# Retention's value and gate projections as seven block products per two tiles, with operations moved between the engines around them

## What was changed

A pair is two neighbouring tiles. Tiles 0 and 1 of each head are projected as before; tiles 2 to 15 in seven pairs. The tokens of the two tiles are the two rows of a block matrix, the halves of the 1024 features its columns; V's and the gate's weights are the four blocks of the other factor. Products r1 to r7 have four matmuls each. Four sums of the tokens (`rsum`) are made on GpSimd per pair, four differences of weights (`rweight`, 2048 columns in 16 bits) on VectorE per head. ScalarE copies r1 into bank 1 and r5 into SBUF (`p5r`), and VectorE adds twice. The gate function of the odd tile (r8) is placed behind the state's scaling in the order. The state's scaling goes from GpSimd to ScalarE; the norm's weight is multiplied into the output weights (`ro_scale`, four ScalarE operations per head) and no longer into the gate. Rotary: two parts in each odd step, keys a group further ahead than queries, two buffers in place of three. Squares of the next norm run in odd steps only. The banks 3, 4, 6 and 7 are handed around for everything but 0, 1, 5 (products) and 2 (output). Operands of 16 bits are fp16 in place of bf16 where products are made. The weight ring uses 10 of its 12 slots in this stage; two hold differences of weights.

```diff
@@ -534,29 +545,59 @@
         if l == 0 and gi == 3:
             yield ("used", ["sums"])
 
-    def rotary(n):
-        r = n + 6
-        if r < 4 * NR:
-            yield ("rotary", r // 4, r % 4)
-            if r % 16 == 15:
-                yield ("used", [("rq", r // 16), ("rk", r // 16)])
+    def rotary(G_, which):
+        if G_ < NR:
+            for part in (2 * which, 2 * which + 1):
+                yield ("rotary", G_, part)
+            if G_ % 4 == 3:
+                yield ("used", [("r" + "qk"[which], G_ // 4)])
 
     def before_retention(t):
         yield from np1.step()
-        if 8 <= t < 14:
-            yield from rotary(t - 14)
+        if t in (8, 10, 12):
+            yield from rotary((t - 8) // 4, int(t > 8))
+
+    def paired(n):
+        return n < NT and n % T >= 2
+
+    def token_pair(n, which):
+
+        if paired(n):
+            for k in which:
+                yield ("rsum", n, k)
 
     yield ("ffn", 0)
     yield from ffn(0, npf, before_retention, begun=(0,))
     yield ("retention",)
+    squares_now, scaled_soon = [], []
     for n in range(NT + 3):
-        if n >= NT - T + 4:
-            yield from npg.step()
+        hh, t = n // T, n % T
+        late = list(npg.step()) if n >= NT - T + 4 else []
+        squares_now += [s for s in late if s[0] == "ms"]
         if 1 <= n <= NT:
             yield ("ret_mix", n - 1)
+        if n < NT and t == 0:
+            yield ("ret_v", n)
+            yield ("ret_v", n + 1)
+        elif n < NT and t == 1:
+            yield ("ret_g", n - 1)
+            yield ("ret_g", n)
+            yield ("rweight", hh, 1)
+        elif n < NT and n % 2 == 0:
+            yield ("r1", n)
+            yield ("r5", n)
+        elif n < NT:
+            yield ("r7", n - 1)
+        if n % 2 == 1 or not paired(n):
+            for s in late:
+                if s[0] == "flip":
+                    yield s
         if n < NT:
-            yield ("ret_v", n)
             yield ("ret_qk", n)
+        if paired(n) and n % 2 == 0:
+            yield ("r2", n)
+        if 1 <= n <= NT and t != 0:
+            yield ("ret_state", n - 1)
         if np1.n < T + 3:
             yield from np1.step()
         if n == NT + 1:
...
@@ -564,20 +605,54 @@
                 yield from gate_up(1, npg, 0, 0, 0, ci, 0, begin=True)
         if 1 <= n <= NT:
             yield ("ret_norm", n - 1)
-            yield ("ret_turn", n - 1)
-        if n < NT:
-            yield ("ret_g", n)
-            if n % T == T - 1 and n < NT - 1:
-                yield ("used", [(nm, n // T, i) for nm in ("rv", "rg") for i in range(2)])
+        if scaled_soon:
+            yield scaled_soon.pop(0)
+        if paired(n) and n % 2 == 1:
+            yield ("r8", n - 1)
+        if n % 2 == 1 or n >= NT:
+            for s in squares_now:
+                yield s
+                scaled_soon.append(("scale",) + s[1:])
+            squares_now = []
+        if paired(n) and n % 2 == 0:
+            yield ("r6", n)
+            if t == T - 2:
+                yield ("used", [("rv", hh, i) for i in range(2)])
+            if t == 2:
+                yield ("rweight", hh, 3)
+        rotated = []
+        if n % 2 == 0:
+            yield from token_pair(n + 2, (0, 1))
+        else:
+            yield from token_pair(n + 1, (2,))
+            rotated += rotary(n // 4 + 1, 0) if n % 4 == 1 else rotary(n // 4 + 2, 1)
+        yield from rotated
+        if paired(n) and n % 2 == 1 and rotated:
+            yield ("r4", n - 1)
         if n >= 3:
             yield ("ret_out", n - 3, 0)
-        if n == NT + 1:
-            yield ("used", [(nm, NR // NG - 1, i) for nm in ("rv", "rg") for i in range(2)])
-        yield from rotary(n)
-        if n >= 3:
+            if paired(n) and n % 2 == 1 and not rotated:
+                yield ("r4", n - 1)
             yield ("ret_out", n - 3, 1)
             if (n - 3) % T == T - 1:
                 yield ("used", [("ro", (n - 3) // T, i) for i in range(2)])
+        if paired(n) and n % 2 == 0:
+            yield ("r3", n)
+            for s in late:
+                if s[0] == "flip":
+                    yield s
+        elif paired(n) and t == T - 1:
+            yield ("used", [("rg", hh, i) for i in range(2)])
+        if n % 2 == 0:
+            yield from token_pair(n + 2, (3,))
+        if n < NT and t == 0:
+            yield ("rweight", hh, 0)
+        if n < NT and t == 2:
+            yield ("rweight", hh, 2)
+            for i in range(2):
+                yield ("ro_scale", hh, i)
+
+    yield from (s for s in scaled_soon if s[2] < npg.n - 1)
 
     def final(t):
         yield ("final", t)
...
@@ -733,7 +811,10 @@
     even_up = xn[2][:].bitcast(F32)
 
     free_slots, free_tags = down_slots()
-    tags_before = {0: [("eo", 3)], 1: free_tags}
+    ret_free, ret_tags = ret_slots()
+    tags_before = {0: [("eo", 3)], 1: free_tags + ["ret sums"]}
+    rweight = [ring[:, s, :].bitcast(PROD) for s in ret_free] + [rweight.bitcast(PROD)]
+    p5r = junk[:].bitcast(F32)
 
...
         return (dsum_pool if b else dsum_dve), (dsum_pool if b else dsum_dve).at(l, gi, b, k)
+
+    def paired(n):
+        return n % T >= 2
+
+    def v_done(n):
+        return bk.freed("ret_v", n) if not paired(n) else bk.freed("r4", n - 1) if n % 2 else bk.freed("r2", n)
+
+    def gs_done(n):
+        return bk.freed("ret_g", n) if not paired(n) else (gs_ok, gs_ok.at(n)) if n % 2 else bk.freed("r3", n)
+
+    def ret_half(nm, hh, i):
+        return w_half((nm, hh, i)).bitcast(PROD)
+
+    def ret_pieces(hh):
+
+        b11, b21, b12, b22 = (ret_half(nm, hh, i) for nm in ("rv", "rg") for i in range(2))
+        t1, t2, t4 = (x.rearrange("p (k c) -> p k c", k=HALF) for x in rweight)
+        return b11, b21, b12, b22, t1, t2, t4
+
+    def ret_tokens(n, row):
+        return hn_of(0)[:, row * HALF:(row + 1) * HALF, n % T * 128:(n % T + 1) * 128]
 
     def down_sum(l, p, k, li):
         return sd[l][p // 2 % 2][k][:, li, (p % 2) * 128:(p % 2 + 1) * 128]
...
@@ -942,7 +1045,7 @@
 
         def bank_ret():
             rot["ret"] += 1
-            return (0, 1, 5)[(rot["ret"] - 1) % 3]
+            return (3, 4, 6, 7)[(rot["ret"] - 1) % 4]
 
         def project(out, lhs, rhs, use):
             n = len(lhs)
...
         for s in order:
             if s[0] in ("ffn", "recurrence", "retention"):
                 stage = s[0]
+                if stage == "retention":
+                    rot["pm"] = 3
             elif s[0] == "flip":
                 _, p, t = s
-                pt = bk.take(pe, {"even": bank8, "recurrence": bank7, "ffn": bank2, "retention": lambda: 6}[stage](), "flip", p, t)
+                pt = bk.take(pe, {"even": bank8, "recurrence": bank7, "ffn": bank2, "retention": bank_ret}[stage](), "flip", p, t)
                 pe.wait_ge(ident_ok, ident_ok.at())
                 pe.wait_ge(*xn_ready(p, t))
                 flip(pt[:, :].bitcast(BF16), xn[t % NXN][:], KD, ("flip", p, t))
...
@@ -1193,26 +1298,63 @@
                 hh, g = G_ // 4, G_ % 4
                 tag = ("r" + "qk"[part // 2], hh)
                 pe.wait_ge(*bk.freed("flip", RT, g * TPG + TPG - 1))
-                p = bk.take(pe, bank6() if stage == "ffn" else bank_ret(), "rotary", G_, part)
+                p = bk.take(pe, bank6() if stage == "ffn" else bank_ret() if part % 2 else 0, "rotary", G_, part)
                 pe.wait_ge(*w_at(tag))
-                w = w_cols(tag)[:, :, (part % 2) * 128:(part % 2 + 1) * 128]
-                project(p[:, 0:GS], [w[:, k, :] for k in range(KD)], hn_cols(g), ("rotary", G_, part))
+                w = w_cols(tag).bitcast(PROD)[:, :, (part % 2) * 128:(part % 2 + 1) * 128]
+                project(p[:, 0:GS], [w[:, k, :] for k in range(KD)], hn_cols(g, hn_of(0)), ("rotary", G_, part))
                 w_done[tag] = ("rotary", G_, part)
             elif s[0] in ("ret_v", "ret_g"):
                 n = s[1]
                 hh, t = n // T, n % T
                 nm = "rv" if s[0] == "ret_v" else "rg"
-                p = bk.take(pe, bank_ret(), s[0], n)
+                p = bk.take(pe, {("ret_v", 0): 0, ("ret_v", 1): 1, ("ret_g", 0): 5, ("ret_g", 1): 1}[s[0], t], s[0], n)
                 pe.wait_ge(*bk.freed("flip", RT, t))
                 for i in range(2):
                     pe.wait_ge(*w_at((nm, hh, i)))
                     w_done[(nm, hh, i)] = (s[0], n)
-                project(p[:, :], hn_rows(t), [w_half((nm, hh, k // 4))[:, k % 4, :] for k in range(KD)], (s[0], n))
+                project(p[:, :], hn_rows(t, hn_of(0)), [ret_half(nm, hh, k // 4)[:, k % 4, :] for k in range(KD)], (s[0], n))
+            elif s[0] in ("r1", "r2", "r3", "r4", "r5", "r6", "r7"):
+                n = s[1]
+                hh = n // T
+                b11, b21, b12, b22, t1, t2, t4 = ret_pieces(hh)
+                p = bk.take(pe, {"r1": 0, "r2": 0, "r5": 5, "r3": 5}.get(s[0], 1), *s)
+                if s[0] == "r1":
```

(210 more changed lines are left out.)

6 lines of the change are left out of this document (1 added, 5 removed).

## The computation

```python
hn = rmsnorm(h, norm_mix_w[1])
q, k, v, g = split(hn @ odd_w_in, [1024, 1024, 2048, 2048])    # 4 heads: q, k 256 wide; v, g 512 wide
qh, kh = rotary(q, pos), rotary(k, pos) * 256 ** -0.5
# chunks of 128 tokens, state of 256 x 512 per head
scores = einsum('bnihd,bnjhd->bnhij', qc, kc) * d_mat
o = scores @ vc + q_dec @ state
state = chunk_decay * state + k_dec.T @ vc
y = (o - mean(o)) * rsqrt(var(o) + EPS) * norm_w               # per head
h = h + (y * silu(g)) @ odd_w_out
```

## Baseline

| | |
|---|---|
| time, median of 3 | 1706.14 us |
| the profiled execution | 1705.09 us, span 1703.3 us |
| TensorE busy | 1655.6 us (97%), granted clock 0.994 to 0.995 on all cores |
| VectorE, ScalarE, GpSimd busy | 1146.4 (67%), 615.1 (36%), 709.8 us (42%) |
| chain that ended last | TensorE 91%, VectorE 4%, issue 2%, others 1% or less each |
| V copies (L1409) and gate functions (L1424) on ScalarE | 597 and 594 ns each |
| gate product with the norm's weight (L1891) and y product (L1886) on GpSimd | 1266 and 1271 ns each |
| VectorE addition of a bank and an SBUF tile into a bank (L1634, in the SwiGLU networks) | 699 ns each |

### Profiler output for the unedited kernel

The page is one execution under the profiler, slowest core; times in us unless marked ns, Lnnn a source line. Parts: engine busy times, 40 slices in busy tenths (PEclk is TensorE's granted clock), DMA queues, the critical chain, the costliest instruction groups (busy, mean ns, idle before and its releaser), DMA issues.

```text
span 1703.3 us, 28840 instructions; the slowest of 8 cores (1701.9 to 1703.3 us)
## 1 busy us (share of the span) xinstructions
PE 1655.6 (97%) x8380; PEld 778.1 (46%) x8380; DVE 1146.4 (67%) x2061; ACT 615.1 (36%) x1101; POOL 709.8 (42%) x860
## 2 busy tenths in 40 slices
PE   5898999999999999999999999999999999999998
PEld 2444455544444444444444444444444444444443
DVE  4655667576786787676666666666776757768658
ACT  4356777321433424322222222223342133333333
POOL 3313576500040040367677677777882002304002
PEclk9999999999999999999999999999999999999999
DMA  8722012132313323432224214115023123221304
GB/s 234 120 46 41 14 24 50 33 62 37 50 32 63 47 35 63 70 54 43 41 40 76 41 32 84 30 33 85 19 42 54 25 50 51 38 50 26 63 1 198
DMA packets 67285, 93.51 MB, mean 55 GB/s; under 512 B 46400, under 2 KB 46656, under 8 KB 67136
## 3 DMA queue, kind: packets, MB, share of 16 engines
q0 software_dynamic: 16704, 60.82, 21.8%
q1 hardware_dynamic: 50144, 30.76, 7.3%
q10 hardware_dynamic: 288, 0.10, 0.0%
HBM read 133.60 MB, written 8.39 MB: 83 GB/s over the span
## 4 chain that ended last, share of the span: by engine, by line
PE 91%; DVE 4%; issue 2%; ACT 1%; DMA 1%; POOL 1%; DVEq 0%; SPq 0%; POOLq 0%; ACTq 0%
PE pm L950 48%; PE pm L960 28%; PE pm L1171 9%; PE pm L1232 1%; PE pm L1237 1%; PE pm L955 1%; DVE h L1432 1%; PE pm L1228 1%; DMA h<-x 1%; DVE hnT L1464 0%; PE pm L1219 0%; DVE arena L1771 0%; ACT junk L1275 0%; DVE arena L1502 0%; DVE arena L1452 0%
## 5 line engine op out<-in xcount | busy, mean ns | idle before, releaser
L1432 DVE TENSOR_TENSOR h<-pm,h 128x512 f32<-128x512 f32 x416 | 282.1, 688 | 139.9 <-PE pm L950 125.0
L950 PE MATMUL pm<-hnT,wring 128*128 128x512 bf16 (+1 forms) x1408 | 325.1, 385 | 10.7 <-DVE hnT L1464 7.8
L950 PE MATMUL pm<-wring,arena 128*128 128x512 bf16 (+1 forms) x1408 | 330.0, 380 | 0.0
L1787 POOL DMA_DIRECT2D wring<-wtiles x116 | 64.7, 564 | 577.2 <-PE pm L960 411.6
L950 PE MATMUL pm<-wring,hnT 128*128 128x512 bf16 x1280 | 301.7, 381 | 0.0
L960 PE MATMUL pm<-hnT,wring 128*128 128x512 f16 x960 | 235.7, 379 | 2.6 <-DVE arena L1571 1.1
L950 PEld LDWEIGHTS pm<-hnT,wring 128*128 128x128 bf16 (+1 forms) x1408 | 137.6, 99 | 175.1 <-issue 20.2
L950 PEld LDWEIGHTS pm<-wring,arena 128*128 128x128 bf16 (+1 forms) x1408 | 136.8, 98 | 161.2 <-issue 0.5
L950 PEld LDWEIGHTS pm<-wring,hnT 128*128 128x128 bf16 x1280 | 122.4, 98 | 133.8 <-issue 1.6
L1634 DVE TENSOR_TENSOR pm<-pm,arena 128x512 f32<-128x512 f32 x80 | 55.9, 699 | 138.5 <-PE pm L960 138.5
L960 PEld LDWEIGHTS pm<-hnT,wring 128*128 128x128 f16 x960 | 93.2, 98 | 118.0 <-issue 7.6
(11 more groups left out here) (165 smaller groups left out, 2366.2 us busy)
## 6 DMA issues: line engine op xcount, KB each, us to landing
wring<-wtiles POOLq DMA_DIRECT2D x116, 512.0 KB, 7.2
h<-x SPq DMA_DIRECT2D x16, 512.0 KB, 9.0
out<-arena SPq DMA_DIRECT2D x16, 512.0 KB, 2.7
arena<-arena SPq DMA_TRANSPOSE x80, 2.4
xn<-positions SPq DMA_DIRECT2D x4, 256.0 KB, 4.0
arena<-ret_norm_w SPq DMA_DIRECT2D x4, 256.0 KB, 7.4
wring<-norm_final_w SPq DMA_DIRECT2D x1, 512.0 KB, 11.1
smask<-c_smask SPq DMA_DIRECT2D x1, 256.0 KB, 13.2
```

The costliest lines, as they stand in the source:

```text
L950: mm = eng.matmul(out, lhsT=lhs[i], rhs=rhs[i], start=i == 0, stop=i == n - 1)
L1432: bk.release(eng.tensor_tensor(out=hs, in0=bk.of(*use)[:, :], in1=hs, op=ALU.add), *use)
L1787: w_in[slot(tag)].mark(eng.dma_start(out=to, in_=dr["wtiles"][issued]), by=16)
```

## Timing with the edit

The edit cost 2.0% of the run time.

The changed kernel takes 1739.86 us (median of four runs, 1730.16 to 1750.14), 1.020 times the time before, with a 95% interval of 1.010 to 1.030. It is slower, where 1689 us was forecast.

A forecast was written before the change was run, and what follows sets the result against it. The prediction took TensorE to bound the retention stage: 1706.1 us minus 24.1 for matmuls removed, plus 3 for waits, 1.5 for weights and head changes and 2.5 for copies, gave 1689 us, range 1682 to 1699 us.

The forecast's parts named there:

- what a pair saves: Retention stage, V and gate: 7 products of 4 matmuls replace 32 matmuls per pair; 28 pairs, 112 matmuls at 0.215 us, 24.1 us.
- 3 us of waits for six pairs: Last tiles: VectorE about 11.8 and GpSimd 11.9 of 12.9 us busy per two steps, called tight; 3 us added.
- ScalarE takes the scalings over, which its idle time holds: Retention stage: ScalarE gets the two state scalings per pair that GpSimd gives up, 1.04 us each there; no charge added.
- The rival: Inside each of 28 pairs, product-copy-addition chain over two banks idles TensorE 1.2 us; 34 us back, 1716 us; slower: 0.07.
- the charges outside the loop: Weight differences on VectorE and later weight loads at three head changes, 1.5 us; copies that products wait for, 2.5 us.
- 1.1 us was estimated: GpSimd's four sums of 512 columns per pair: 1.1 us each, 4.4 us together, against 4.6 us of work given up.

## Afterwards

### Why the prediction was wrong

**Right: what a pair saves.** The forecast was 112 matmuls fewer at 0.215 us, 0.86 us per pair. The matmuls and transposes went from 8380 to 8268, and in heads 0 to 2 a pair went from 16.42 to 15.55 us, 0.87 us less.

**Wrong, the main cause: the last head was charged by busy time.** The prediction summed each engine's work for two late steps (VectorE 11.8, GpSimd 11.9 of 12.9 us), called it tight and charged 3 us of waits for six pairs. Measured, the last head cost 22.9 us between its tiles 52 and 63: a lead of 9.4 us on the kernel before became a lag of 13.5 us. The late pairs formed a loop between the queues of ScalarE, TensorE and GpSimd. The pair from tile 58 to tile 60 took 21.0 us in place of 14.0 us before, with VectorE busy 11.8, GpSimd 12.4 and ScalarE 9.1 of the 21.0 us: none of them was full, and still TensorE had to wait. Its scores-times-V matmuls (`ret_mix`) waited for the copy of the odd tile's V; on ScalarE that copy stood behind the norm of y of the even tile, the gate function and the two squares of the next norm (2.3 us); this norm of y waited for GpSimd's root; the root stood behind three sums of tokens (3.7 us); and these stood behind GpSimd's work on the odd tile before, which had itself waited for that tile's V copy and matmuls. From the y norm of tile 52 to that of tile 63 the kernel before took 87.9 us and the changed one 110.8 us, where 5 us less were due.

The Trainium skill, "TensorE: Matmul & The Clock Gate", section "Architectural detail: the array is 16× 32×32, not 1× 128×128", calls the queues of ScalarE, VectorE and GpSimd strict FIFO. The trace agrees: the V copy, whose product was done at about 1239.7 us, started at 1245.25 us, behind four operations listed ahead of it.

The runs bear the cause out. With the squares put behind the V copy the kernel's shortest run took 1716.3 us, against 1730.2 us with them ahead. With the sums of tokens of the six late pairs left out the shortest run took 1714.5 us, and with both edits the kernel took 1705.0 us, no longer slower than before. With one of the four sums moved one step later, and nothing left out, it took 1723.6 us. With pairs in the first three heads only it took 1695.2 us, 10.6 us less than before: the gain is real, and the last head's pairs, with the squares paired as they need it, cost it and 24 us more.

**Wrong: ScalarE was dismissed by its idle time.** "ScalarE takes the scalings over, which its idle time holds" was true of its time, and it was the queue in which TensorE's next operand stood. The squares could not simply go back to one per step: in the pairs the gate's partial result (`p5r`) lives in the same SBUF buffer (`junk`) that the squares write, from the copy of r5 until the gate function of the odd tile. So both squares of a pair fall into the gap right behind that function, which is right ahead of the V copy.

**The rival named the right kind of fault, in the wrong place.** It was a chain inside each pair (product, copy, product, addition), at 1.2 us for all 28 pairs. In heads 0 to 2 that chain costs next to nothing: a pair saves its full 0.87 us. The large waits fell on the six late pairs alone, up to 6.0 us each, and they were for one copy that stood behind other work.

**Too small: the charges outside the loop.** 4 us in all were set down for weights, changes of head and copies. The pairs of three heads should have saved 21 x 0.86 = 18.1 us, and the kernel with pairs in three heads was 10.6 us faster, so 7.5 us went in them. Most of it goes at retention's entry, where TensorE is busy 45.1 of 50 us (740 to 790 us; 50 of 50 before) and waits for VectorE, which has 41.0 us of work there in place of 37.0 (waits of the changed kernel, core 6, 735 to 791 us):

```profile
PE pm L1063 <- DVE pm L1913: 1.7, 1, 1.7
PE pm L1053 <- DVE arena L1909: 1.5, 1, 1.5
PE pm L1379 <- DVE arena L1951: 0.9, 1, 0.9
```

A change of head costs about 1.2 us: seven pairs are 6.1 us, and from tile 17 to 33 and from 33 to 49 the kernel gained 4.9 and 5.0 us.

**Not foreseen: the entry of the next network.** From the y norm of tile 63 to the end of the span the changed kernel took 10.3 us more than the kernel before. Some 2 us of that are no loss, as this norm came 3.8 us behind its tile's matmuls in place of 6.0 us. The other 8 us were lost in the next 18 us: a first transpose of the next network waited 4.7 us for a scaled row of the norm, which queued on GpSimd behind the late tiles' work, and the granted clock averaged 0.84 there, where it was 1.00 before. With squares moved and sums left out about as much was lost (4.9 us of waits for two scaled rows, granted clock 0.82), so a lead of 11.6 us at the last tile's matmuls shrank to 2.8 us; that is why this version came out level with before and not faster. With the last head tile by tile no such wait and no low clock stood there. Which operation should move to free these rows wasn't tested.

### What to carry to other kernels

Where every engine works through a fixed list, count a new stretch by its loop as well as by busy time: follow one operand of the bounding engine back through each queue, with what is listed ahead of it, until you are at the same operation one period earlier; the period can't be shorter than that loop, however idle the engines are (here 21.0 us, with no engine but TensorE busy for over 12.4 us). Do this for the busiest variant of the stage (here the last head, where the next norm joins in), not for its typical step, and put the copy that the bounding engine waits for ahead of work that only has to be done some time. A change that gains in three quarters of a stage and loses in the last can be made in three quarters: that was worth 35 us here.

### What the runs showed of the hardware

TensorE's granted clock fell behind its long pauses, and the first matmuls after such a pause then cost nearly double. Busy time in stretches of 5 us, and the matmuls of r1 and r2 behind the pause of 5.48 us (core 6 of the changed kernel; the clock is the third number from the end):

```profile
1265.00:1270.00 5.00, 2.53 (x6) 1.11 (x8) 1.09 (x3) 1.75 (x5) 2.94 (x4) 0.61 0.12 26
1270.00:1275.00 5.00, 5.00 (x21) 2.25 (x20) 1.84 (x5) 2.10 (x4) 0.81 (x2) 0.71 0.00 0
```

```profile
1267.47 1.06 PE L1374 MATMUL pm<-arena 128*128 128x512 bf16 x2 [5.48 <-ACT arena L1569]
...
1269.17 1.91 PE L1063 MATMUL pm<-wring,hnT 128*128 128x512 f16 x4
...
1272.96 1.03 PE L1063 MATMUL pm<-wring,hnT 128*128 128x512 f16 x4
```

Four matmuls take 1.91 us at the 1.2 GHz level and 1.03 us a little later at 2.4 GHz; over the last head the clock averages 0.92. Not every pause did it: in the 5 us stretches in which the pauses of 2.68, 5.99 and 5.48 us ended the clock averaged 0.70, 0.66 and 0.61, in those of the pauses of 1.72 and 2.80 us it was 1.00. These matmuls are on the loop: from the first `ret_mix` matmul to the next V copy it took 5.1 us behind the pause of 5.99 us and 6.6 us behind that of 5.48 us. That the low clock is why the pauses grew from 1.7 and 2.7 us to 6.0 us is not shown, as the pause of 5.99 us came with the clock at 1.00 ahead of it. The Trainium skill, "TensorE: Matmul & The Clock Gate", section "What's actually happening", states that the engine's clock drops to 1.2 GHz after idling; the trace agrees for the pause of 5.48 us shown.

A sum of 512 columns in fp16 on GpSimd took 1.16 us (L2117) to 1.30 us (L2115) in the mean, where 1.1 us was estimated from 768 columns at 1.64 us; in the late pairs shown it took 1.15 to 1.16 us.
